# Router logits of an expert layer: float32 activations stationary, eight weight columns moving, and a routing step one pass earlier

## The chip, the cores and the metric

The kernel runs on the 8 cores of one Trainium2 chip. Each core computes one of the 8 batch elements on its own, so all cores run the same program on other data. The metric is the device time in microseconds (us) of the slowest core. Each core has engines that run side by side with instruction queues of their own: PE (matrix products; its weight loads are shown as PEld), DVE and ACT (elementwise work), POOL (elementwise work, and here it issues gathers, scatters and weight loads), SP (issues transfers). They wait for one another by semaphores.

## The reference, cut to what matters

Two layers; the second has a mixture of experts in place of the dense feed-forward part. Per core there are 2048 tokens of width 1024.

```
h = rmsnorm(x, g_ffn[i])
logits = einsum('btd,de->bte', h.astype(f32), w_router.astype(f32))   # 8 experts
top_v, top_i = top_k(logits, 2)
top_w = softmax(top_v)
gate = top_w scattered over the experts
out = sum over e of gate[..., e] * swiglu(h, w_e_gate[e], w_e_up[e], w_e_down[e])
x = x + out
```

The router's product stays in float32. Each expert computes only the tokens that chose it, so before the first expert can start, every token must know its two experts and its place in their lists.

## The kernel before

The tokens are 16 tiles of 128. The stage in question is the **route stage**, between the mixer of layer 2 and the experts. It is written by hand as one loop per engine over passes `it`, 0 to 20, with several tiles in different phases in each pass. The order on an engine is the order of the code. For tile tt:

- pass tt: PE multiplies the mixer's output by the output projection (`wout_tile_pe`, L1639, 16 matmuls of 512 columns, bf16) into one of two pairs of PSUM banks; DVE adds the residual (L1969, `add`) and so frees the pair; ACT squares and sums the row for the norm (L949 and the two lines behind it).
- pass tt+1: DVE scales the tile to the normalized float32 `h32` (L1670, two buffers); POOL casts it to bf16 (L2071) and SP stores that to DRAM for the experts' gathers.
- pass tt+2: PE transposes the tile, 8 blocks of 128x128 in float32 (L1875); ACT copies the result to `h32T` (L1917, two buffers).
- pass tt+3: PE forms the logits (L1885): 8 calls, one for each block of 128 of the 1024 features, add up in PSUM.

Four tiles make a block b (0 to 3). In the logits product the weights `wr` (128 features by 8 experts) are the stationary operand and the 128 tokens move, so the logits come as 8 partitions by 128 tokens. When a block is complete:

- pass 4b+6: DVE copies the 8x512 logits out of PSUM (L1981, `lgT`).
- pass 4b+7: PE transposes them back to tokens by experts (L1891, 4 transposes) after the product of that pass; DVE, behind `add` and the scale of that pass, copies them (L1988, `lg`) and runs a chain of small operations that ends in the mask `Mb` of the two chosen experts and the difference of their logits, `w2d`. I call these 14 operations, from `lg` to `w2d`, **part A(b)**.
- pass 4b+8: PE counts with small bf16 matmuls how many tokens chose each expert before this one (L1898 to L1901); ACT takes an exponential; DVE, behind `add` and the scale of that pass, runs **part B(b)**: the two weights and, for both choices, the row of the token in the expert's list (`ix0`, `ix1`); POOL, behind the cast of that pass, writes the entries to DRAM with 8 indirect transfers of 128 rows (L2079).

Small DVE operations wait for each other by the semaphore `rv`, whose counts are listed in `RV`. Passes 16 to 20 have no new tile. When all 32 transfers have landed, SP loads the table of the first expert, POOL gathers its tokens, PE transposes them (L2167) and the expert's matmuls begin (L2201). Weight pieces of the first expert are loaded by POOL in passes 3 and 5.

Of the kernel before, what the change touches and what calls it, by code (L numbers as in the profile page):

```python
# [223 lines left out]
def make_sems(K, es, nc):  # L224
    def ev(name, per=0):
        return Sig(es, nc, name, per, 1)
# [34 lines left out]
    s.fg, s.fs, s.fa, s.fd, s.fadd = ev("fg"), ev("fs"), ev("fa"), ev("fd"), ev("fadd")  # L261

    s.rld, s.mts, s.xq, s.h3 = dma("rld"), dma("mts"), [dma(f"xq{i}") for i in range(4)], [dma(f"h3{i}") for i in range(3)]
    s.rtc, s.rlg, s.rlt, s.rrk, s.rw, s.rv, s.cast, s.rdone = ev("rtc"), ev("rlg"), ev("rlt"), ev("rrk"), ev("rw"), ev("rv"), ev("cast"), ev("rdone")

    s.wgu, s.wdn = [dma(f"wgu{i}") for i in range(3)], [dma(f"wdn{i}") for i in range(5)]
    s.mtab, s.xs, s.ys, s.yg, s.yout = dma("mtab"), dma("xs"), [dma(f"ys{i}") for i in range(4)], [dma(f"yg{i}") for i in range(8)], dma("yout")
# [6 lines left out]
def make_tiles(K, nc):  # L274
# [113 lines left out]
    t.idx = ring("idx", 2, [128, NT], I32, 199680, 64)  # L388
    t.wr = at("wr", [128, 8, 8], F32, 199808)
    t.rt = at("rt_t", [128, 16], F32, 200064)  # L390
    t.lgT = at("lgT", [128, 512], F32, 200128)
    t.mcum = at("mcum", [128, NT + 1, NEXP], BF16, 202176)
    o = 202464
    t.r = {}
# [1439 lines left out]
def ffn_sp(K, e):  # L1834
# [17 lines left out]


RV = {n: i for i, n in enumerate((
    "lgT", "lg", "m1", "t8a", "t8b", "tma", "mk1", "lg2", "m2", "t8c", "t8d", "tmb", "mk2", "Mb", "w2d",
    "M", "d8", "mx", "mkA", "mkB", "w1", "w1r", "w2n", "W", "W2", "Ws", "u0", "me0", "u1", "me1", "slot", "s0", "lo", "s1", "ix0", "hi", "ix1", "mcs", "mcu"))}


def rv_at(b, name):

    return 1 + len(RV) * b + RV[name] + 1


def route_pe(K, e):
    s, t, ps = K.s, K.t, K.ps
    for it in range(21):
        if it < NT:
            wout_tile_pe(K, e, 1, it)
        tt = it - 2
        if 0 <= tt < NT:  # L1870
            e.wait_ge(s.hb.h, s.hb.at(tt, 3))
            if tt >= 1:
                e.wait_ge(s.rtc.h, s.rtc.at(tt - 1))
            for c in range(8):
                ins = e.transpose(K.psall[:, 2048 + c * 128:2048 + (c + 1) * 128], t.h32[tt % 2][:, TT(c)], t.cst[:, 0, :])  # L1875
            ins.then_inc(s.tr.h, 1)
        tt = it - 3
        if 0 <= tt < NT:
            e.wait_ge(s.rtc.h, s.rtc.at(tt))
            if tt == 0:  # L1880
                e.wait_ge(s.rld.h, s.rld.at(3))
            if tt % 4 == 0 and tt:
                e.wait_ge(s.rv.h, rv_at(tt // 4 - 1, "lgT"))
            for c in range(8):
                ins = e.matmul(ps[6][0:8, TT(tt % 4)], t.wr[:, c, :], t.h32T[tt % 2][:, c, :], start=(c == 0), stop=(c == 7))  # L1885
            ins.then_inc(s.rlg.h, 1)
        if it >= 7 and it % 4 == 3:
            b = (it - 7) // 4
            e.wait_ge(s.rv.h, rv_at(b, "lgT"))
            for j in range(4):  # L1890
                ins = e.transpose(ps[7][:, 32 + j * 8:40 + j * 8], t.lgT[0:8, TT(j)], t.cst[0:8, 0, 0:8])  # L1891
            ins.then_inc(s.rlt.h, 1)
        if it >= 8 and it % 4 == 0:
            b = (it - 8) // 4
            e.wait_ge(s.rv.h, rv_at(b, "Mb"))

            for j in range(4):
                e.matmul(ps[7][:, j * 8:(j + 1) * 8], t.cstb[:, 5, :], t.r["Mb"][:, j, :], start=True, stop=False)  # L1898
                for i in range(j):
                    e.matmul(ps[7][:, j * 8:(j + 1) * 8], t.onesb[:], t.r["Mb"][:, i, :], start=False, stop=False)  # L1900
                ins = e.matmul(ps[7][:, j * 8:(j + 1) * 8], t.onesb[:], t.mcum[:, b, :], start=False, stop=True)  # L1901
            ins.then_inc(s.rrk.h, 1)

    for i in range(4):
        e.matmul(ps[6][:, 0:8], t.onesb[:], t.r["Mb"][:, i, :], start=(i == 0), stop=False)
    e.matmul(ps[6][:, 0:8], t.onesb[:], t.mcum[:, 3, :], start=False, stop=True).then_inc(s.rrk.h, 1)


def route_act(K, e):
    s, t = K.s, K.t  # L1910
    for it in range(21):
        tt = it - 2
        if 0 <= tt < NT:
            e.wait_ge(s.tr.h, s.tr.at(tt, 3))
            if tt >= 2:
                e.wait_ge(s.rlg.h, s.rlg.at(tt - 2))
            e.copy(out=t.h32T[tt % 2][:], in_=K.psall[:, 2048:3072].rearrange("p (c t) -> p c t", c=8)).then_inc(s.rtc.h, 1)  # L1917
        if it < NT:
            e.wait_ge(s.radd.h, s.radd.at(it, 1))
            norm_act(K, e, t.sq1[it % 2], t.xres[:, it, :], 3, it)  # L1920
        if it >= 8 and it % 4 == 0:
            b = (it - 8) // 4
            e.wait_ge(s.rv.h, rv_at(b, "w2d"))
            w2 = t.r["w2"][:]
            e.activation(out=w2, in_=w2, func=AF.Exp).then_inc(s.rw.h, 1)


def route_dve(K, e):
    s, t, ps = K.s, K.t, K.ps
    r = t.r  # L1930
# [24 lines left out]
        e.tensor_tensor(out=r[out][:], in0=r[x][:], in1=y, op=op).then_inc(s.rv.h, 1)  # L1955

    e.memset(t.mcum[:, 0, :], 0.0).then_inc(s.rv.h, 1)
    for it in range(21):
        if it < NT:
            tt = it  # L1960
            b0 = (tt % 2) * 2
# [15 lines left out]
            scale_dve(K, e, 3, t.h32[tt % 2][:], t.xres[:, tt, :], t.gain1, tt).then_inc(s.hb.h, 1)  # L1977
        if it >= 6 and it % 4 == 2:
            b = (it - 6) // 4
            e.wait_ge(s.rlg.h, s.rlg.at(4 * b + 3))  # L1980
            e.tensor_copy(out=t.lgT[0:8, :], in_=ps[6][0:8, :]).then_inc(s.rv.h, 1)  # L1981
        if it >= 7 and it % 4 == 3:
            b = (it - 7) // 4
            if b == 0:
                e.wait_ge(s.rld.h, s.rld.at(3))
            e.wait_ge(s.rlt.h, s.rlt.at(b))
            after(b, "lg")
            e.tensor_copy(out=r["lg"][:], in_=ps[7][:, 32:64].rearrange("p (a b) -> p a b", a=4)).then_inc(s.rv.h, 1)  # L1988
            top(b, "lg", "m1", ("t8a", "t8b", "tma"), "mk1")
            after(b, "lg2")  # L1990
            e.scalar_tensor_tensor(out=r["lg2"][:], in0=r["mk1"][:], scalar=-1e30, in1=r["lg"][:], op0=ALU.mult, op1=ALU.add).then_inc(s.rv.h, 1)
            top(b, "lg2", "m2", ("t8c", "t8d", "tmb"), "mk2")
            if b:
                e.wait_ge(s.rrk.h, s.rrk.at(b - 1))
            two(b, "Mb", "Mb", "mk1", r["mk2"][:], ALU.add)
            two(b, "w2d", "w2", "m2", r["m1"][:], ALU.subtract)
        if it >= 8 and it % 4 == 0:
            b = (it - 8) // 4
            ix = slice(4 * b, 4 * b + 4)

            two(b, "M", "M", "mk1", r["mk2"][:], ALU.add)
# [51 lines left out]
def route_pool(K, e):  # L2053
    s, t, dr = K.s, K.t, K.dr

    e.wait_ge(s.mp.h, s.mp.at(95, 1))
    for it in range(21):
        if it == 3:
            first_gu(K, e, (0, 1))
        if it == 5:  # L2060
# [4 lines left out]
        if 0 <= tt < NT:  # L2065
# [3 lines left out]
            if tt >= 3:  # L2069
                e.wait_ge(s.h3[tt % 3].h, s.h3[tt % 3].at(tt // 3 - 1))  # L2070
            e.tensor_copy(out=t.hbr[tt % 3][:], in_=t.h32[tt % 2][:]).then_inc(s.cast.h, 1)  # L2071
        if it >= 8 and it % 4 == 0:
            b = (it - 8) // 4
            if b == 0:
                e.wait_ge(s.mt0.h, s.mt0.at(0))
            for q in range(2):
                e.wait_ge(s.rv.h, rv_at(b, f"ix{q}"))
                for tt in range(4 * b, 4 * b + 4):
                    e.indirect_dma_start(out=dr["mt"], out_offset=bass.IndirectOffsetOnAxis(ap=t.idx[q][:, tt:tt + 1], axis=0),  # L2079
                                         in_=t.meta[:, tt, q, :], in_offset=None).then_inc(s.mts.h, 16)  # L2080
# [616 lines left out]
```

## Time and profile before

| | |
|---|---|
| runs (us) | 4339.44, 4350.8, 4404.45; median 4350.8 |
| profiled execution | 4343.31 us; span of its slowest core 4341.7 us |
| spans of the cores | 4311.0 to 4341.7 us |
| PE, PEld | busy 3902.7 us (90%), 2325.9 us (54%) |
| DVE, ACT, POOL | busy 1531.5 us (35%), 1870.2 us (43%), 825.1 us (19%) |
| granted PE clock, mean | 0.967 |
| route stage, first L1639 to last L2079 | 2729.2 to 2861.4 us of the span |

The profile is of one execution, on the slowest core (core 3). A busy share is an average over stages with different limits, so for a change in one stage the rows of that stage count: which engine waits, and for whom, at each place. A matmul's record gives its whole latency, and records overlap; the pace is the distance between starts. The lines in the rows of the trace are those of the kernel before.

### The profile page before, as it was taken

How to read it: one execution, taken by the hardware profiler on the slowest of the kernel's cores; microseconds unless marked ns; L12 is line 12 of the kernel's file. 1: busy time of each engine (PE TensorE's matmuls, PEld its weight loads, DVE VectorE, ACT ScalarE, POOL GpSimd, SP SyncE). 2: the span in 40 equal slices, each digit the busy share in tenths (PEclk: the TensorE clock that was granted, in tenths of full speed). 3: DMA queues.
4: the chain of work that ended last, by engine and by line, in shares of the span. 5: the costliest groups of instructions: out<-in, count | busy, mean ns of one | idle time of the engine just before them, and what ended most of it. 6: DMA issues, size and time to landing. Idle time of an engine off the chain costs nothing.

```text
span 4341.7 us, 86713 instructions; the slowest of 8 cores (4311.0 to 4341.7 us)
## 1 busy us (share of the span) xinstructions
PE 3902.7 (90%) x31237; PEld 2325.9 (54%) x31237; DVE 1531.5 (35%) x3222; ACT 1870.2 (43%) x2751; POOL 825.1 (19%) x959
## 2 busy tenths in 40 slices
PE   5888888899999998988988899959989899998994
PEld 2555554444444443655545444546758667576571
DVE  4555555522422224555554422521112112111134
ACT  3688898922422113788898722311101111111112
POOL 0121222233100000021221233321211111111201
PEclk8999999999999999999999999979999999999997
DMA  5001211042573340001211132638879788787897
GB/s 134 2 14 26 45 41 39 24 75 40 160 147 96 79 92 34 9 10 29 47 45 35 38 56 34 146 70 147 158 134 163 144 148 151 142 147 138 165 191 215
DMA packets 116521, 391.73 MB, mean 90 GB/s; under 512 B 19184, under 2 KB 30960, under 8 KB 97904
## 3 DMA queue, kind: packets, MB, share of 16 engines
q0 software_dynamic: 65008, 275.09, 35.9%
q1 hardware_dynamic: 51072, 110.65, 8.0%
q8 instruction: 291, 4.77, 0.5%
q14 instruction: 150, 1.23, 0.1%
HBM read 576.98 MB, written 49.61 MB: 144 GB/s over the span
## 4 chain that ended last, share of the span: by engine, by line
PE 74%; ACT 8%; issue 7%; DMA 6%; DVE 4%; POOL 1%; DVEq 0%; SPq 0%; ACTq 0%; POOLq 0%
PE ps L2201 17%; PE ps L2223 9%; PE ps L1555 8%; PE ps L1746 7%; PE ps L763 5%; PE ps L787 4%; ACT PT L991 4%; PE ps L1569 4%; PE ps L1768 3%; PE ps L839 2%; PE ps L764 2%; PE ps L1639 2%; PE ps L805 2%; DMA yt<-yst,mtab_t 2%; PE ps L843 1%
## 5 line engine op out<-in xcount | busy, mean ns | idle before, releaser
L991 ACT ACTIVATE PT<-ps 128x1024 bf16<-128x1024 f32 x1024 | 1026.2, 1044 | 195.9 <-PE ps L764 192.0
L2201 PE MATMUL ps<-xgT,wgu_t 128*128 128x256 bf16 (+1 forms) x7168 | 852.9, 283 | 76.5 <-issue 32.4
L2201 PEld LDWEIGHTS ps<-xgT,wgu_t 128*128 128x128 bf16 x7168 | 710.6, 99 | 220.2 <-issue 82.7
L2272 ACT ACTIVATE sge<-ps 128x304 f32<-128x304 f32 x448 | 166.7, 421 | 742.9 <-PE ps L2201 731.8
L2223 PE MATMUL ps<-wdn_t,aT 128*128 128x512 bf16 x2072 | 455.5, 379 | 3.7 <-DVE yst L2313 3.7
L2337 DVE TENSOR_TENSOR aT<-ps,sge 128x304 bf16<-128x304 f32 x448 | 191.8, 469 | 636.6 <-PE ps L2201 636.6
L1555 PE MATMUL ps<-hT,wm_t 128*128 128x512 bf16 x1536 | 362.9, 379 | 0.0
L2223 PEld LDWEIGHTS ps<-wdn_t,aT 128*128 128x128 bf16 x2072 | 200.8, 98 | 240.0 <-issue 7.5
L1746 PE MATMUL ps<-hT,wf_t 128*128 128x512 bf16 x1408 | 304.7, 379 | 0.0
L1581 ACT ACTIVATE sg<-ps,vec 128x512 bf16<-128x512 f32 x192 | 131.7, 687 | 353.4 <-PE ps L1555 352.7
L1555 PEld LDWEIGHTS ps<-hT,wm_t 128*128 128x128 bf16 x1536 | 150.3, 98 | 181.3 <-issue 0.2
L1746 PEld LDWEIGHTS ps<-hT,wf_t 128*128 128x128 bf16 x1408 | 137.6, 98 | 165.0
L787 PEld LDWEIGHTS ps<-Va,PT 128*128 128x128 bf16 x4096 | 154.6, 98 | 123.3 <-issue 123.3
L787 PE MATMUL ps<-Va,PT 128*128 128x65 bf16 x4096 | 215.3, 195 | 4.9 <-DVE nd L1134 3.0
L2111 POOL DMA_DIRECT2D wgu_t<-wE x112 | 60.7, 543 | 703.8 <-PE ps L2201 703.2
L1600 DVE TENSOR_TENSOR tm<-ps,sg 128x512 f32<-128x512 f32 x128 | 88.5, 692 | 242.9 <-PE ps L1569 223.4
L2285 ACT ACTIVATE yst<-ps,mtab_t 128x512 f32<-128x512 f32 x32 | 20.5, 684 | 330.3 <-PE ps L2223 328.5
L2313 DVE TENSOR_SCALAR yst<-ps,mtab_t 128x512 f32<-128x512 f32 (+1 forms) x48 | 34.4, 745 | 343.3 <-DMA yt<-yst,mtab_t 229.0
L1768 PE MATMUL ps<-wd_t,aF 128*128 128x512 bf16 x704 | 154.2, 379 | 0.0
L763 PE MATMUL ps<-qs,kA 64*128 64x512 bf16 x256 | 98.2, 384 | 56.7 <-ACT PT L991 54.3
L1782 ACT ACTIVATE sgf<-ps 128x512 f32<-128x512 f32 x88 | 47.8, 594 | 235.5 <-PE ps L1746 235.4
L1260 DVE SCALAR_TENSOR_TENSOR Sst<-Sst,dec,ps 128x128 f32<-128x128 f32 x240 | 82.8, 345 | 185.2 <-PE ps L893 183.3
(301 smaller groups left out, 5988.9 us busy)
## 6 DMA issues: line engine op xcount, KB each, us to landing
wgu_t<-wE POOLq DMA_DIRECT2D x112, 1024.0 KB, 9.8
wdn_t<-wEd POOLq DMA_DIRECT2D x112, 512.0 KB, 7.0
wf_t<-wF POOLq DMA_DIRECT2D x22, 1024.0 KB, 8.2
ropeAt<-ropeA SPq DMA_DIRECT2D x40, 512.0 KB, 4.2
wm_t<-wM POOLq DMA_DIRECT2D x48, 384.0 KB, 4.6
xrb<-x SPq DMA_DIRECT2D x19, 512.0 KB, 5.9
xra<-x SPq DMA_DIRECT2D x16, 512.0 KB, 9.6
x<-xrb SPq DMA_DIRECT2D x16, 512.0 KB, 6.9
```

Source lines behind the costliest of these rows:

```text
L763: e.matmul(ps[b][:], lhs[0], rhs[0], start=True, stop=True)
L787: ins = e.matmul(ps[4][:, 65 * q:65 * q + 65], t.PT[sl % 3][:, TT(4 * o + q)], v[o], start=first, stop=last, skip_group_check=True)
L991: e.activation(out=t.PT[sl % 3][:], in_=src, func=AF.Exp, scale=scale).then_inc(s.ex.h, 1)
L1555: ins = e.matmul(ps[tb][:], wg[:, k, :], t.hT[:, k, TB(tb)], start=(k == 0), stop=(k == 7))
L1569: ins = e.matmul(ps[4 + tb][:], wp[:, k, :], t.yT[br][:, k, TB(tb)], start=(k == 0), stop=(k == 3))
L1581: e.activation(out=t.sg[i % 2][:], in_=ps[tb][:], func=AF.Sigmoid, bias=t.vec[l][:, col:col + 1], scale=1.0).then_inc(s.msg.h, 1)
L1746: ins = e.matmul(ps[b + 2 * v + i][:], wv[:, v, c, k, :], t.hT[:, k, TB(2 * hf + i)], start=(k == 0), stop=(k == 7))
L1768: ins = e.matmul(ps[b + half][:], t.aF[(c + 10) % 22][:, TT(tl)], t.wd[:, c, half * 512:(half + 1) * 512], start=(c == 0), stop=(c == 21))
L2201: ins = e.matmul(ps[banks[2 * v + i]][:, 0:b - a], wv[:, v, c, k, :], t.xgT[:, k, a:b], start=(k == 0), stop=(k == 7))
L2223: ins = e.matmul(ps[DN_BANKS[half][i]][:], at_cols(t, 4 * q + c, at, at + 128), wv[:, c, :], start=(q == 0 and c == 0), stop=(q == 6 and c ...
L2272: e.activation(out=t.sge[n % 3][:, 0:HALF], in_=ps[GU_BANKS[ch % 2][i]][:, 0:HALF], func=AF.Silu).then_inc(s.es.h, 1)
L2337: e.tensor_tensor(out=at_cols(t, ch, i * HALF, i * HALF + HALF), in0=ps[GU_BANKS[ch % 2][2 + i]][:, 0:HALF], in1=t.sge[n % 3][:, 0:HALF], ...
```

## The change

The operands of the logits product change places: the activations `h32T` (128 features by 128 tokens) are now the stationary operand and the 8 columns of `wr` move. The result is 128 tokens by 8 experts, as the chain on DVE wants it; the four tiles of a block stand side by side in 32 columns of one PSUM bank. The copy `lgT`, its buffer, the four transposes back and their semaphore go. `lg` is copied from that bank in pass 4b+6, directly behind the product's last tile, and part A follows it there. Part B, the counting matmuls, the exponential and the indirect transfers move from pass 4b+8 to pass 4b+7. There are 20 passes instead of 21.

```diff
             if tt % 4 == 0 and tt:
-                e.wait_ge(s.rv.h, rv_at(tt // 4 - 1, "lgT"))
+                e.wait_ge(s.rv.h, rv_at(tt // 4 - 1, "lg"))
+            col = 8 * (tt % 4)
             for c in range(8):
-                ins = e.matmul(ps[6][0:8, TT(tt % 4)], t.wr[:, c, :], t.h32T[tt % 2][:, c, :], start=(c == 0), stop=(c == 7))
+                ins = e.matmul(ps[6][:, col:col + 8], t.h32T[tt % 2][:, c, :], t.wr[:, c, :], start=(c == 0), stop=(c == 7))
             ins.then_inc(s.rlg.h, 1)
         if it >= 7 and it % 4 == 3:
             b = (it - 7) // 4
-            e.wait_ge(s.rv.h, rv_at(b, "lgT"))
-            for j in range(4):
-                ins = e.transpose(ps[7][:, 32 + j * 8:40 + j * 8], t.lgT[0:8, TT(j)], t.cst[0:8, 0, 0:8])
-            ins.then_inc(s.rlt.h, 1)
-        if it >= 8 and it % 4 == 0:
-            b = (it - 8) // 4
             e.wait_ge(s.rv.h, rv_at(b, "Mb"))
...
         if it >= 6 and it % 4 == 2:
             b = (it - 6) // 4
-            e.wait_ge(s.rlg.h, s.rlg.at(4 * b + 3))
-            e.tensor_copy(out=t.lgT[0:8, :], in_=ps[6][0:8, :]).then_inc(s.rv.h, 1)
-        if it >= 7 and it % 4 == 3:
-            b = (it - 7) // 4
             if b == 0:
                 e.wait_ge(s.rld.h, s.rld.at(3))
-            e.wait_ge(s.rlt.h, s.rlt.at(b))
+            e.wait_ge(s.rlg.h, s.rlg.at(4 * b + 3))
             after(b, "lg")
-            e.tensor_copy(out=r["lg"][:], in_=ps[7][:, 32:64].rearrange("p (a b) -> p a b", a=4)).then_inc(s.rv.h, 1)
+            e.tensor_copy(out=r["lg"][:], in_=ps[6][:, 0:32].rearrange("p (a b) -> p a b", a=4)).then_inc(s.rv.h, 1)
...
-        if it >= 8 and it % 4 == 0:
-            b = (it - 8) // 4
+        if it >= 7 and it % 4 == 3:
+            b = (it - 7) // 4
```

The last two lines stand for the same edit in the loops of ACT, DVE and POOL.

On PE, at the last output-projection tile (pass 15). Before, with `L1891` the transposes back of block 2 and `L1898` the first of its counting matmuls:

```order
L1639 MATMUL ps<-wo_t,mT 128x512 x16
L1875 MATMUL ps<-cst,h_1_215 128x128 x8
L1885 MATMUL ps<-h32T_216,wr 8x128 x8
L1891 MATMUL ps<-cst,lgT 128x8 x4
L1875 MATMUL ps<-cst,h_0_214 128x128 x8
L1885 MATMUL ps<-h32T_217,wr 8x128 x8
L1898 MATMUL ps<-r_Mb,cstb 128x8
```

The same place of the changed kernel, where the lines are L1638, L1874, L1885 and L1892:

```order
L1638 MATMUL ps<-wo_t,mT 128x512 x16
L1874 MATMUL ps<-cst,h_1_215 128x128 x8
L1885 MATMUL ps<-wr,h32T_216 128x8 x8
L1892 MATMUL ps<-r_Mb,cstb 128x8
L1895 MATMUL ps<-mcum,onesb 128x8
```

The transposes back are gone, the product is 128x8 instead of 8x128, and the counting of block 2 stands ahead of the transposes and the product of the next pass instead of behind them.

On DVE, at the seam between part A and part B of block 2. Before, `r_Mb` and the `r_w` behind it end part A(2), `h_1_215` is the scale of tile 15, and `r_M` begins part B(2):

```order
L1955 TENSOR_TENSOR r_Mb<-r_mk_230,r_mk_231 128x32 [waits rrk,rv]
L1955 TENSOR_TENSOR r_w_243<-r_m_240,r_m_239 128x4 [waits rv]
L1670 SCALAR_TENSOR_TENSOR h_1_215<-xres,ssq,gain_174 128x1024 [waits cast,nrm,tr]
L1955 TENSOR_TENSOR r_M<-r_mk_230,r_mk_231 128x32 [waits rv]
L1955 TENSOR_TENSOR r_t_229<-r_M,rt_t 128x32 [waits rv]
```

In the changed kernel, `xres` is the `add` of tile 15 and `h_0_214` the scale of tile 14:

```order
L1949 TENSOR_TENSOR r_Mb<-r_mk_229,r_mk_230 128x32 [waits rrk,rv]
L1949 TENSOR_TENSOR r_w_242<-r_m_239,r_m_238 128x4 [waits rv]
L1963 TENSOR_TENSOR xres<-xres,ps 128x1024 [waits po,d_xq3]
L1669 SCALAR_TENSOR_TENSOR h_0_214<-xres,ssq,gain_174 128x1024 [waits cast,nrm,tr]
L1949 TENSOR_TENSOR r_M<-r_mk_229,r_mk_230 128x32 [waits rv]
```

Both parts of block 2 have moved up by one tile, so that the scale of tile 15 is no longer between them. Where it went shows at the end of part B(2). Before, `mcum` is the last operation of part B(2), and part A(3) begins with the copy `r_lg`:

```order
L2034 TENSOR_REDUCE r_lg_228<-r_Mb 128x8 [waits rv]
L2036 TENSOR_TENSOR mcum<-mcum,r_lg_228 128x8 [waits rv]
L1981 COPY lgT<-ps 8x512 [waits rlg]
L1988 COPY r_lg<-ps 128x32 [waits rlt,rv]
L1943 TENSOR_REDUCE r_m_239<-r_lg 128x4 [waits rv]
```

The same place of the changed kernel:

```order
L2024 TENSOR_REDUCE r_lg_227<-r_Mb 128x8 [waits rv]
L2026 TENSOR_TENSOR mcum<-mcum,r_lg_227 128x8 [waits rv]
L1669 SCALAR_TENSOR_TENSOR h_1_215<-xres,ssq,gain_174 128x1024 [waits cast,nrm,tr]
L1978 COPY r_lg<-ps 128x32 [waits rlg,rv]
L1937 TENSOR_REDUCE r_m_238<-r_lg 128x4 [waits rv]
```

The scale of tile 15 now stands behind part B(2), and the copy `r_lg` of block 3 directly behind it.

## Rows read from the trace of the kernel before

**Rows 1.** The page, chain that ended last: shares of the span by engine and line.
```profile
PE 74%; ACT 8%; issue 7%; DMA 6%; DVE 4%; POOL 1%; DVEq 0%; SPq 0%; ACTq 0%; POOLq 0%
```
**Rows 2.** Chain in order of time, 2839 to 2890: start us, us, what.
```profile
2839.83 0.69 DVE lgT L1981
2840.65 0.40 PE ps L1891 x4
2841.21 0.20 DVE r_lg L1988
...
2851.82 0.96 POOL mt L2079
...
2860.47 3.93 DMA mt<-meta,idx
...
2879.64 1.88 PE ps L2167 x16
```
**Rows 3.** PE timeline, blocks 2 and 3: start, us, engine, line, xcount [idle<-releaser].
```profile
2819.13 3.63 PE L1639 MATMUL ps<-wo_t,mT 128*128 128x512 bf16 x16
2822.59 1.04 PE L1875 MATMUL ps<-cst,h 128*128 128x128 f32 x8
2823.56 1.91 PE L1885 MATMUL ps<-h32T,wr 128*8 128x128 f32 x16
2825.40 0.41 PE L1891 MATMUL ps<-cst,lgT 8*128 8x8 f32 x4
2826.66 1.06 PE L1875 MATMUL ps<-cst,h 128*128 128x128 f32 x8 [0.85 <-DVE h L1670]
...
2831.09 0.22 PE L1900 MATMUL ps<-r_Mb,onesb 128*128 128x8 bf16 x3
...
2832.59 1.94 PE L1875 MATMUL ps<-cst,h 128*128 128x128 f32 x8 [1.25 <-DVE h L1670]
2834.46 4.34 PE L1885 MATMUL ps<-h32T,wr 128*8 128x128 f32 x32
2840.65 0.38 PE L1891 MATMUL ps<-cst,lgT 8*128 8x8 f32 x4 [1.85 <-DVE lgT L1981]
```
**Rows 4.** PEld timeline near 157 us: weight loads of another float32 product.
```profile
157.47 0.97 PEld L864 LDWEIGHTS ps<-cst,sp 128*128 128x128 f32 x8
```
**Rows 5.** Groups by line and shape: busy us, mean ns of one, idle before.
```profile
L864 PEld LDWEIGHTS ps<-cst,sp 128*128 128x128 f32 x512 | 64.2, 197 | 1.4 <-issue 1.4
...
L1900 PE MATMUL ps<-r_Mb,onesb 128*128 128x8 bf16 x24 | 1.6, 166 | 0.0
```
**Rows 6.** DVE timeline, blocks 2 and 3: start, us, operation.
```profile
2819.30 0.68 DVE L1981 COPY lgT<-ps 8x512 f32<-8x512 f32 x1 [0.91 <-PE ps L1885]
2822.93 1.22 DVE L1969 TENSOR_TENSOR xres<-xres,ps 128x1024 f32<-128x1024 f32 x1 [2.95 <-PE ps L1639]
...
2826.33 0.18 DVE L1988 COPY r_lg<-ps 128x32 f32<-128x32 f32 x1
...
2831.04 1.28 DVE L1670 SCALAR_TENSOR_TENSOR h<-xres,ssq,gain 128x1024 f32<-128x1024 f32 x1
2832.24 0.18 DVE L1955 TENSOR_TENSOR r_M<-r_mk,r_mk 128x32 f32<-128x32 f32 x1
...
2845.36 0.19 DVE L1955 TENSOR_TENSOR r_M<-r_mk,r_mk 128x32 f32<-128x32 f32 x1
```
**Rows 7.** Granted clock by stretch (the 1.00, 0.58 or 0.50 ahead of DMA share).
```profile
2780.00:2828.00 48.00, 45.55 (x310) 27.81 (x308) 33.59 (x79) 18.44 (x37) 23.82 (x24) 1.00 0.39 78
2828.00:2832.00 4.00, 2.06 (x29) 1.50 (x26) 2.87 (x12) 1.09 (x2) 0.00 (x0) 1.00 0.41 69
2832.00:2835.00 3.00, 2.41 (x11) 1.94 (x12) 2.27 (x9) 0.33 (x1) 1.04 (x1) 0.58 0.11 30
2836.00:2842.00 6.00, 3.19 (x30) 2.40 (x28) 3.61 (x17) 0.00 (x0) 1.95 (x3) 1.00 0.35 84
```
**Rows 8.** POOL timeline, 2725 to 2842: the cast that waits for a store.
```profile
2764.62 1.04 POOL L2071 CAST hbr<-h 128x1024 bf16<-128x1024 f32 x1 [16.72 <-DMA h<-hbr]
```
**Rows 9.** DVE timeline, block 0: the scale that waits for that cast.
```profile
2765.90 1.28 DVE L1670 SCALAR_TENSOR_TENSOR h<-xres,ssq,gain 128x1024 f32<-128x1024 f32 x1 [1.60 <-POOL hbr L2071]
```

More of the change, by code:

```diff
@@ L263, in make_sems @@
     s.rld, s.mts, s.xq, s.h3 = dma("rld"), dma("mts"), [dma(f"xq{i}") for i in range(4)], [dma(f"h3{i}") for i in range(3)]
-    s.rtc, s.rlg, s.rlt, s.rrk, s.rw, s.rv, s.cast, s.rdone = ev("rtc"), ev("rlg"), ev("rlt"), ev("rrk"), ev("rw"), ev("rv"), ev("cast"), ev("rdone")
+    s.rtc, s.rlg, s.rrk, s.rw, s.rv, s.cast, s.rdone = ev("rtc"), ev("rlg"), ev("rrk"), ev("rw"), ev("rv"), ev("cast"), ev("rdone")
     s.wgu, s.wdn = [dma(f"wgu{i}") for i in range(3)], [dma(f"wdn{i}") for i in range(5)]
@@ L390, in make_tiles @@
     t.rt = at("rt_t", [128, 16], F32, 200064)
-    t.lgT = at("lgT", [128, 512], F32, 200128)
     t.mcum = at("mcum", [128, NT + 1, NEXP], BF16, 202176)
@@ L1854 @@
 RV = {n: i for i, n in enumerate((
-    "lgT", "lg", "m1", "t8a", "t8b", "tma", "mk1", "lg2", "m2", "t8c", "t8d", "tmb", "mk2", "Mb", "w2d",
+    "lg", "m1", "t8a", "t8b", "tma", "mk1", "lg2", "m2", "t8c", "t8d", "tmb", "mk2", "Mb", "w2d",
     "M", "d8", "mx", "mkA", "mkB", "w1", "w1r", "w2n", "W", "W2", "Ws", "u0", "me0", "u1", "me1", "slot", "s0", "lo", "s1", "ix0", "hi", "ix1", "mcs", "mcu"))}
@@ L1865, in route_pe @@
     s, t, ps = K.s, K.t, K.ps
-    for it in range(21):
+    for it in range(20):
         if it < NT:
@@ L1910, in route_act @@
     s, t = K.s, K.t
-    for it in range(21):
+    for it in range(20):
         tt = it - 2
@@ L1957, in route_dve @@
     e.memset(t.mcum[:, 0, :], 0.0).then_inc(s.rv.h, 1)
-    for it in range(21):
+    for it in range(20):
         if it < NT:
@@ L1996, in route_dve @@
             two(b, "w2d", "w2", "m2", r["m1"][:], ALU.subtract)
-        if it >= 8 and it % 4 == 0:
-            b = (it - 8) // 4
+        if it >= 7 and it % 4 == 3:
+            b = (it - 7) // 4
             ix = slice(4 * b, 4 * b + 4)
@@ L2056, in route_pool @@
     e.wait_ge(s.mp.h, s.mp.at(95, 1))
-    for it in range(21):
+    for it in range(20):
         if it == 3:
@@ L2071, in route_pool @@
             e.tensor_copy(out=t.hbr[tt % 3][:], in_=t.h32[tt % 2][:]).then_inc(s.cast.h, 1)
-        if it >= 8 and it % 4 == 0:
-            b = (it - 8) // 4
+        if it >= 7 and it % 4 == 3:
+            b = (it - 7) // 4
             if b == 0:
```

## Prediction

> **What bounds the kernel now.** I read the page first. Its chain that ended last is 74% PE [rows 1], but that is an average over stages, so I read the route stage by itself: the chain in order of time, then the timelines of PE, DVE and POOL. The end of the stage is a chain without slack [rows 2]: DVE copies `lgT`, PE transposes it back, DVE runs part A(3) and part B(3), POOL issues eight indirect transfers from 2851.82, the last lands 3.93 us after 2860.47, and PE has the first expert's tokens at 2879.64. From 2841.21, when `lg` of block 3 is copied, to 2879.64 nothing changes in the code but line numbers. Whatever moves that copy moves the end of the kernel by as much, since from there each core's experts follow. So the whole question is: **when is `lg` of block 3 copied, compared with 2841.21?**
>
> Ahead of the end, the stage is a stream of tiles. PE hardly idles there (its 0.85 and 1.25 us in rows 3 are waits for a scale from DVE, about one such wait a block), and DVE has idle time, 2.95 us at one place [rows 6]. A tile is 3.46 us of output projection (2819.13 to 2822.59), 0.97 us of transposes (to 2823.56) and 1.84 us of product (to 2825.40) [rows 3], 6.27 in all.
>
> **The product itself.** Each float32 call is two records: x16 for 8 calls [rows 3]. Before, a record loads 8 columns and moves 128: 1.84 / 16 = 0.115 us. Now it loads 128 columns and moves 8. No row shows this shape. The nearest row has the same kind of load, a float32 activation tile of 128 columns in a true product, with 128 moving: x8 loads in 0.97 us [rows 4]. With 0.197 us for the last one alone [rows 5], the pace is (0.97 - 0.20) / 7 = 0.11 us. There load and movement overlap, and either could be the one that sets 0.11. The lower bound is the transpose back, also float32 with a load of 128 columns and 8 moving, but one record per call: (0.41 - 0.20) / 3 = 0.07 us [rows 3]. The upper bound is load and movement one after the other at the pace of before and a few ns: 0.12. I take **0.11**, since that row is a true product: 16 x 0.11 = 1.77 us, a gain of 0.07 us per tile. With 0.07 it would be 1.12, and the gain 0.72.
>
> The bf16 matmuls of the counting have the same shape, 128 columns loaded and 8 moved, and a pace of (0.22 - 0.17) / 2 = 0.025 us (x3 at 2831.09 in rows 3, the latency in rows 5). One might price the product by them, 16 x 0.025 = 0.4 us. The Trainium skill speaks against that (TensorE: Matmul & The Clock Gate, section on weight-path perf modes): the fast weight load needs 128 columns and an input that is not float32. By its rule for a plain load, columns divided by 1.2 ns, a record costs 107 ns and the product 1.71 us, an estimate of that page. The sum here goes by the row with 0.11.
>
> **What goes.** The transposes back, 0.35 us of PE per block (four in 0.41 with the last one's latency [rows 3]), and the `lgT` copy, 0.68 us of DVE [rows 6]. In blocks 0 to 2 DVE has that time idle. In block 3 both lie on the chain: from 2839.83 to 2841.21, **1.38 us** [rows 2], go.
>
> **What moves.** In the stream, let P be the end of the product of tile 4b+3. Part A now starts at P and takes 4.15 us (2841.21 [rows 2] to 2845.36 [rows 6]) to 4.71 (2826.33 to 2831.04 [rows 6], where a cast on POOL ran beside it). The `add` of the next tile, ready at P + 3.8 (2822.93 against 2819.13), starts up to 0.9 late, but its bank pair is asked for only two tiles on. Then come `add` 1.14, a scale 1.2, part B, `add`, scale: 7.6 us for part B (2832.24 to 2839.83 [rows 6, 2]). The scale of tile 4b+7 is ready at P + 4.4 + 2.34 + 7.6 + 2.34 + 0.25 = P + 16.9. PE wants it at P + 2 x 6.20 + 0.36 for the counting (from 2825.40 the transposes back take as long) + 3.46 = P + 16.2. So PE waits some 0.7 us once a block, as it waits today (0.85 in block 2, rows 3). The stream gains 0.35 + 4 x 0.07 = 0.6 us a block at most, in two blocks ahead of tile 11. What is gained in the first six tiles is lost: the scale at 2765.90 waits for a cast, and that for a store that the weight loads hold up until 2764.62 [rows 8, 9]; transfers keep their time. I take **0.5 us** earlier for the product of tile 11, with 1.5 either way, because the waits in it are differences of large numbers. POOL's transfers move too: its cast now stands behind them instead of ahead in that pass, and a scale two tiles on waits for that cast. Seven steps from 2851.82 to 2860.47 are 1.24 us each [rows 2], so eight are 9.9 us, with a cast of 1.04 [rows 8] about 11, and DVE gets there about two tiles, 12.4 us, later: hidden, with about 1 us to spare.
>
> **The end.** Part A(2) starts at 2819.3 - 0.5 = 2818.8 (the time of `lgT` in rows 6). Add 4.4 for part A(2): 2823.2. The `add` of tile 15 and the scale of tile 14, 2.34: 2825.5. Part B(2), 7.6: 2833.1. This is 6.7 us earlier than today's 2839.8. But the scale of tile 15, today ahead of part B(2) at 2831.04 [rows 6], is now behind it: 1.2, done at 2834.3, and PE starts the transposes of tile 15 at 2834.6 instead of 2832.59. Behind them on PE stand the products of tiles 14 and 15. Today these 6.2 us (2832.59 to 2838.8 [rows 3]) run beside part B(2) and cost nothing; now their cover is gone and DVE waits for all of them. They are slow, because PE has idled and the granted clock has fallen to 0.58 in that stretch, back to 1.00 after it [rows 7]: the transposes take 1.87 instead of 0.97 and the first products are slow. Now PE idles longer ahead of them, some 6 us instead of two times 1.3. With the same mix: 1.87 + 4.34. With both products at half clock: 1.87 + 4 x 1.77 = 9.0. I take 7.1, nearer to the measured mix, so `lg` is copied at 2834.6 + 7.1 + 0.2 = **2841.9**, against 2841.21.
>
> **The sum:** 0.7 us later. The profiled execution took 4343.31 us, with it 4344.0. The median of the runs shown, 4350.8, stands 7.5 us above that execution and 4339.44 stands 3.9 below; the three have a mean of 4344.5. I predict **4345**. The difference is a hundredth of what could be told: a measurement of this kernel tells a change of some 2%, 87 us, from none.
>
> **The rivals.**
> - *Cheap load.* The record costs 0.07. The stream gains up to 0.6 more per tile, but DVE then has 9.4 + 4.4 + 7.6 us of work per block plus casts beside it, so PE would wait for the scales: I give it 1 us in the stream and 1.4 at the end (32 records by 0.04). About 2.5 us earlier than my sum: 4342. For it: the transpose back has the shape. Against: one record per call, not two, so it is another kind of pass.
> - *DVE or POOL late in every block.* The two parts now stand closer behind each other, and the spare of 0.7 and 1 us is small. If the scale comes 2 us later in each of three blocks, 4351. For it: PE already waits for scales. Against: DVE idles 2.95 us once a block even in rows 6.
> - *The clock falls in the whole stage* (slower than before). At present it is at 1.00 through the stream, 2780 to 2828, where PE is busy 45.55 of 48 us [rows 7], and PE moves 128 columns in every product record. Now the products move 8, which leaves 3.46 of 6.2 us per tile with long movement, and the transposes. If PE counted as idle in between and got half its clock, 16 tiles x 6.2 us would be added: 99 us, 4443, 2.3% slower. It decides once nearly the whole stage falls. For it: 0.58 at 2832, right behind 4 us with 2.06 us of PE work. Against: those 2.06 us are mostly transposes and products, and the output projection lies in every tile of the stream. The Trainium skill (same page, Part 1) says that the default is throttled and that activity releases the throttle; whether loads with 8 moving columns are activity, no run here shows yet.
> - *The exposed tail is half as long again* at half clock, 9.0 instead of 7.1: `lg` at 2843.8, 2.6 us later than today, 4346. It belongs to my forecast and is its far side.
>
> **How the numbers follow.** My forecast, between 2.5 us earlier and 4 later: 0.80. Cheap load: 0.11. Late in every block: 0.06. Clock: 0.02. Something that gains 87 us: 0.01, as no wait of that size lies in the stage but the gather's, which stays. Nearly all cases lie within 10 us of each other, less than the runs shown differ, so the range is that of the runs: 4334 to 4362. Faster by over 2%: 0.01; within 2%: 0.97; slower by over 2%: 0.02.
>
> **What would show it.** The product's 16 records should take 1.7 to 1.85 us in the stream; 1.1 is the cheap load. On DVE, part B(2) should end near 2833, the scale of tile 15 should follow it, and ahead of the last `r_lg` copy there should be a wait for PE of 6 to 9 us where today there is 0.71. The granted clock should stay at 1.00 to about 2825 and be 0.5 where the transposes of tile 15 begin. The prediction is wrong if the stage from the first output projection to the last indirect transfer, 132 us today, changes by more than 5 us.

## The result and the profile after

The changed kernel is slower by a quarter of a per cent: the ratio of its time to that of the kernel before is **1.0027, 95% interval 1.0016 to 1.0038**, some 7 to 16 us. The medians of 20 runs each are 4354.6 and 4342.09 us; executions in which the cores of one die were held back (up to 4.8 ms) stand in these medians and not in the ratio. Repeated (run e1) the ratio was again 1.0027, interval 1.0010 to 1.0043. The predicted range, 4334 to 4362 us, holds the median, and "within 2%" holds too. But I had placed the change at 0.7 us, and it costs at least ten times that.

The page of the profiled execution (core 2 is now the slowest) hardly shows it. Its span lies below that of before:

```profile
span 4340.5 us, 86171 instructions; the slowest of 8 cores (4310.8 to 4340.5 us)
PE 3864.8 (89%) x30779; PEld 2333.5 (54%) x31165; DVE 1527.8 (35%) x3218; ACT 1869.0 (43%) x2751; POOL 827.0 (19%) x959
PE 72%; ACT 8%; issue 8%; DMA 7%; DVE 4%; POOL 1%; DVEq 0%; SPq 0%; ACTq 0%; POOLq 0%
```

The last line answers to rows 1. One execution differs from the next by as much as the effect, and the maximum over eight cores blurs it further. So from here on I measure the **route stage**: on each core, from the first record of the logits product to the start of the last indirect transfer of POOL, as a mean over the eight cores. In the kernel before it is 120.6 us and, executed again (e7), 120.4; in the changed kernel 126.4 and 127.4 (e1). This is 6 to 7 us, seen in every repetition.

Where they go is seen on the core of the rows of before, core 3. PE, timeline (start, us, engine, line, form, count, and in brackets idle time and who ended it):

```profile
2736.70 1.85 PE L1885 MATMUL ps<-wr,h32T 128*128 128x8 f32 x16
2738.41 3.61 PE L1638 MATMUL ps<-wo_t,mT 128*128 128x512 bf16 x16
...
2773.68 1.06 PE L1874 MATMUL ps<-cst,h 128*128 128x128 f32 x8 [1.17 <-issue]
2774.58 2.00 PE L1885 MATMUL ps<-wr,h32T 128*128 128x8 f32 x16
2776.44 5.13 PE L1638 MATMUL ps<-wo_t,mT 128*128 128x512 bf16 x16
...
2802.41 1.06 PE L1874 MATMUL ps<-cst,h 128*128 128x128 f32 x8 [2.20 <-DVE h L1669]
2803.31 3.30 PE L1885 MATMUL ps<-wr,h32T 128*128 128x8 f32 x16
2806.47 5.47 PE L1638 MATMUL ps<-wo_t,mT 128*128 128x512 bf16 x16
2811.78 0.49 PE L1874 MATMUL ps<-cst,h 128*128 128x128 f32 x3
2813.50 0.27 PE L1874 MATMUL ps<-cst,h 128*128 128x128 f32 x1 [1.23 <-issue]
2814.24 0.64 PE L1874 MATMUL ps<-cst,h 128*128 128x128 f32 x4 [0.48 <-issue]
...
2816.43 5.30 PE L1638 MATMUL ps<-wo_t,mT 128*128 128x512 bf16 x16
2821.56 1.04 PE L1874 MATMUL ps<-cst,h 128*128 128x128 f32 x8
...
2833.40 1.94 PE L1874 MATMUL ps<-cst,h 128*128 128x128 f32 x8 [6.07 <-DVE h L1669]
2835.13 6.83 PE L1885 MATMUL ps<-wr,h32T 128*128 128x8 f32 x32
```

Three things are to be seen, against rows 3. The product in the stream is what I said: its 16 records take 1.71 us (2736.70 to 2738.41), 1.84 before. But behind a wait of 2.20 us its records last 3.30 instead of 1.85, and the output projection behind them 5.47 instead of 3.6; two more projections take 5.13 and 5.30. At the end, all 32 product records are slow, 6.83 us against 4.34. The same core by stretches, with the granted clock as the number after the busy times (0.91, 1.00, 0.76, 0.65, 0.50), answers to rows 7:

```profile
2760.00:2780.00 20.00, 18.84 (x129) 12.67 (x128) 12.74 (x35) 7.97 (x16) 8.45 (x9) 0.91 0.84 168
2780.00:2800.00 20.00, 19.96 (x142) 13.46 (x139) 13.03 (x43) 6.42 (x12) 5.29 (x6) 1.00 0.15 54
2800.00:2820.00 20.00, 16.10 (x75) 10.04 (x75) 9.03 (x15) 6.79 (x14) 10.42 (x11) 0.76 0.12 41
2820.00:2843.00 23.00, 15.89 (x109) 14.88 (x107) 9.53 (x33) 4.68 (x8) 10.56 (x10) 0.65 0.05 14
2843.00:2860.00 17.00, 0.65 (x19) 0.59 (x19) 7.36 (x42) 0.21 (x1) 4.86 (x6) 0.50 0.19 50
```

Before, this core ran the whole stream, to 2832, at 1.00 [rows 7]. Now it drops to half clock, 1.2 instead of 2.4 GHz, three times before the end. And on DVE, at the end of part B(2), where rows 6 have the seam:

```profile
2831.26 0.17 DVE L2026 TENSOR_TENSOR mcum<-mcum,r_lg 128x8 bf16<-128x8 bf16 x1
2831.86 1.28 DVE L1669 SCALAR_TENSOR_TENSOR h<-xres,ssq,gain 128x1024 f32<-128x1024 f32 x1 [0.43 <-issue]
2843.23 0.19 DVE L1978 COPY r_lg<-ps 128x32 f32<-128x32 f32 x1 [10.09 <-PE ps L1885]
```

Part B(2), then the scale of tile 15, then 10.09 us in which DVE does nothing. Before, DVE waited 0.71 us for the transposes back in that place:

```profile
2841.21 0.19 DVE L1988 COPY r_lg<-ps 128x32 f32<-128x32 f32 x1 [0.71 <-PE ps L1891]
```

One more wait is new, and core 3 does not show it. On core 0, DVE comes to part A(0) 4 us behind the end of its product, as the scale ahead of it waits for POOL's cast; PE stands still ahead of the counting until the mask `Mb` is there, and the output projection behind it is slow:

```profile
2761.93 1.28 DVE L1669 SCALAR_TENSOR_TENSOR h<-xres,ssq,gain 128x1024 f32<-128x1024 f32 x1 [3.85 <-POOL hbr L2061]
2763.14 0.18 DVE L1978 COPY r_lg<-ps 128x32 f32<-128x32 f32 x1
...
2768.48 0.17 PE L1892 MATMUL ps<-r_Mb,cstb 128*128 128x8 bf16 x1 [2.25 <-DVE r_Mb L1949]
...
2768.85 5.03 PE L1638 MATMUL ps<-wo_t,mT 128*128 128x512 bf16 x16
```

As a mean over the cores this wait takes 1.3 us of the stream, and 1.5 in e1; the kernel before has none.

For the stage, as a mean over the eight cores:

| mean over cores, us | stage | first product to last record of the output projection | from there to transposes of tile 15 | transposes of tile 15 and last two products, to the start of the last record | half clock within the stream |
|---|---|---|---|---|---|
| before, and again (e7) | 120.6, 120.4 | 80.7, 80.0 | 11.1, 11.3 | 5.9, 6.1 | 1.3, 1.3 |
| changed, and again (e1) | 126.4, 127.4 | 85.0, 85.1 | 13.1, 13.8 | 8.2, 8.2 | 13.7, 13.2 |

The last column is the time, between the first product record and the last record of the output projection, in which the trace has the granted clock at 0.5.

### The profile page after: what moved, and what is told of

It is laid out like the page before. It is cut to its first block, busy times and chain, and to the rows that moved or that the text cites. A ratio compares the mean times of both kernels' runs of the same rounds, so it can differ in the third digit from the quotient of the medians.

```text
span 4340.5 us, 86171 instructions; the slowest of 8 cores (4310.8 to 4340.5 us)
## 1 busy us (share of the span) xinstructions
PE 3864.8 (89%) x30779; PEld 2333.5 (54%) x31165; DVE 1527.8 (35%) x3218; ACT 1869.0 (43%) x2751; POOL 827.0 (19%) x959
## 4 chain that ended last, share of the span: by engine, by line
PE 72%; ACT 8%; issue 8%; DMA 7%; DVE 4%; POOL 1%; DVEq 0%; SPq 0%; ACTq 0%; POOLq 0%
PE ps L2191 17%; PE ps L2213 9%; PE ps L1554 7%; PE ps L1745 7%; PE ps L762 4%; PE ps L786 4%; ACT PT L990 4%; PE ps L1568 4%; PE ps L1767 3%; PE ps L838 2%; PE ps L763 2%; DMA yt<-yst,mtab_t 2%; PE ps L804 2%; DMA wgu_t<-wE 2%; PE ps L842 1%
## 5 line engine op out<-in xcount | busy, mean ns | idle before, releaser
L2213 PE MATMUL ps<-wdn_t,aT 128*128 128x512 bf16 x1965 | 438.5, 379 | 6.0 <-DVE yst L2303 3.4
```

The source lines that it names most:

```text
L2213: ins = e.matmul(ps[DN_BANKS[half][i]][:], at_cols(t, 4 * q + c, at, at + 128), wv[:, c, :], start=(q == 0 and c == 0), stop=(q == 6 and c ...
```

## The experiments

**The theories.** CLOCK: a product that moves 8 columns instead of 128 leaves PE with so little to do that the clock falls at waits that it used to survive. ORDER: part A and part B, one pass earlier, make PE wait for scales, and at the end uncover its last work; the clock merely follows the waits. The changed kernel was run again:

> The changed kernel once more, beside the others on the same chip. The measure of the route stage is, here and below, the time from the first record of the logits product to the last indirect transfer of POOL, as a mean over the eight cores of the profiled execution: 120.6 us before, 126.4 us in the changed kernel. Both theories: 125 to 128 us, and 5 to 15 us more than before in the whole.

Stage 127.4 us, ratio 1.0027, as expected.

**e2, 128 columns moved in the changed kernel.** The router's 8 columns are read 16 times over. Pace and loads stay, and so does the order. Only the movement differs.

```diff
-                ins = e.matmul(ps[6][:, col:col + 8], t.h32T[tt % 2][:, c, :], t.wr[:, c, :], start=(c == 0), stop=(c == 7))
+                ins = e.matmul(ps[6][:, TT(tt % 4)], t.h32T[tt % 2][:, c, :], t.wr[:, c, :].unsqueeze(1).to_broadcast([128, 16, 8]), start=(c == 0), stop=(c == 7))
...
-            e.tensor_copy(out=r["lg"][:], in_=ps[6][:, 0:32].rearrange("p (a b) -> p a b", a=4)).then_inc(s.rv.h, 1)
+            e.tensor_copy(out=r["lg"][:], in_=ps[6].rearrange("p (a b) -> p a b", a=4)[:, :, 0:8]).then_inc(s.rv.h, 1)
```

> The changed kernel, but each product record moves 128 columns, the 8 router columns repeated 16 times; the loads of 128 columns and the order stay, and lg is copied from the first 8 of each 128. Theory CLOCK (the clock falls because products that move 8 columns leave PE with too little to do): the two or three falls to half clock per core in the stream vanish, the last 32 product records take 4 to 5 us instead of 6.8, the stage shrinks from 126.4 to 121 to 123 us, and the whole by 3 to 6 us. Rival ORDER (the stage is longer because part B now stands ahead of the scale, and any fall of the clock only follows from PE's waits): the falls stay, stage 125 to 128 us.

Measured: stage 124.5 us, half clock in the stream 3.8 us instead of 13.7, last transposes and products 6.5 us instead of 8.2. Its times were too few for a ratio, so the 3 to 6 us less that I expected of the whole are not shown. The PE timeline of core 0 has a wait of the same length as the one above:

```profile
2817.15 1.06 PE L1874 MATMUL ps<-cst,h 128*128 128x128 f32 x8 [2.18 <-DVE h L1669]
2818.05 1.95 PE L1884 MATMUL ps<-wr,h32T 128*128 128x128 f32 x16
2819.84 3.61 PE L1638 MATMUL ps<-wo_t,mT 128*128 128x512 bf16 x16
```

2.18 us of idling, and behind them the product at full speed and 3.61 us of output projection, against 5.47 behind 2.20 us in the changed kernel. One pair could be luck, and waits of 2.5 us were followed by falls here too; the table behind e11 counts them over all cores. With the half clock gone from 13.7 to 3.8 us, CLOCK is a cause. But only 2 to 3 of the 6 to 7 us came back, less than I expected, so it is not the only one.

**e3 and e9, the swap with the passes of before.** The operands exchanged, no transposes back, but part A in pass 4b+7, and part B, the counting, the exponential and the transfers in pass 4b+8.

```diff
-    for it in range(20):
+    for it in range(21):
...
-        if it >= 7 and it % 4 == 3:
-            b = (it - 7) // 4
+        if it >= 8 and it % 4 == 0:
+            b = (it - 8) // 4
...
             e.tensor_copy(out=r["lg"][:], in_=ps[6][:, 0:32].rearrange("p (a b) -> p a b", a=4)).then_inc(s.rv.h, 1)
+        if it >= 7 and it % 4 == 3:
+            b = (it - 7) // 4
             top(b, "lg", "m1", ("t8a", "t8b", "tma"), "mk1")
```

The first two edits stand in all of the engines' loops.

> Operands exchanged and no transposes back, but part A stays in pass 4b+7 and part B, the counting, the exponential and the indirect transfers in pass 4b+8, as before; only the small copy of lg stands where the copy of lgT stood. Theory CLOCK: the clock falls in the stream as in the changed kernel, stage 122 to 126 us. Rival ORDER: no more falls than before, stage 118 to 120 us, a little under the kernel before (0.35 us per block and 1.4 us at the end less).

> The swap with the passes of before once more, since its first round left too few undisturbed times. Stage 120 to 123 us with 8 to 12 us of the stream at half clock and the last transposes and products at 8.2 us, as in its first execution (121.3, 11.1, 8.2); as a whole 0 to 6 us slower than before. If the clock were not a cause it would be level with before or faster.

Stage 121.3 and 119.3 us, half clock in the stream 11.1 and 8.5 us, last transposes and products 8.2 us both times. The first had too few times for a ratio; the second gave 1.0007, interval 0.9994 to 1.0020, no difference. The same kernel differs by 2.0 us of stage between two executions, so less than that is not read from a single one. Most of the loss is gone with the old passes, so ORDER is a cause. But the clock falls without it as well, which ORDER had excluded. PE, core 0 of e9, behind a wait for a scale that the kernel before has too, though at most 2.4 us long there:

```profile
2789.13 1.10 PE L1874 MATMUL ps<-cst,h 128*128 128x128 f32 x8 [3.19 <-DVE h L1669]
2790.03 3.42 PE L1885 MATMUL ps<-wr,h32T 128*128 128x8 f32 x16
2793.31 5.35 PE L1638 MATMUL ps<-wo_t,mT 128*128 128x512 bf16 x16
...
2817.89 1.06 PE L1874 MATMUL ps<-cst,h 128*128 128x128 f32 x8 [0.79 <-DVE h L1669]
2818.79 1.85 PE L1885 MATMUL ps<-wr,h32T 128*128 128x8 f32 x16
2820.49 5.30 PE L1638 MATMUL ps<-wo_t,mT 128*128 128x512 bf16 x16
```

The second one is the sharper case: an idle time of 0.79 us, shorter than the 0.85 in rows 3, behind which core 3 of the kernel before kept its clock for nearly 6 us more, and yet the projection behind it takes 5.30. So the length of the idle time alone does not decide.

**e4, the order alone.** The old product, with weights stationary, with its copy `lgT` and transposes back, in the passes of the changed kernel; the transposes back move to pass 4b+6 too.

```diff
-        if it >= 7 and it % 4 == 3:
-            b = (it - 7) // 4
+        if it >= 6 and it % 4 == 2:
+            b = (it - 6) // 4
             e.wait_ge(s.rv.h, rv_at(b, "lgT"))
...
-        if it >= 8 and it % 4 == 0:
-            b = (it - 8) // 4
+        if it >= 7 and it % 4 == 3:
+            b = (it - 7) // 4
```

> The old product with weights stationary and its lgT copy and transposes back, but all of it, and part A, in pass 4b+6, part B and the counting in pass 4b+7, the order of the changed kernel. PE waits for the copy once a block, 1.3 us, so 4 us come on top that neither theory is about. Theory CLOCK: no falls in the stream beyond those of before, the last products at the old mix of 4 to 5 us, stage 122 to 125 us. Rival ORDER: everything that the changed kernel loses and these 4 us, 129 to 131 us, with the falls of the changed kernel.

Stage 131.0 us, half clock in the stream 8.1 us, last transposes and products 6.1. Ratio 1.0019, interval 1.0006 to 1.0032. The time is what ORDER said, but it does not test the order by itself: PE waits for the copy for 8.8 us in the stream, not for the 4 that I had allowed, and its idle time there is 9.7 us, against 5.8 in the changed kernel. The clock is between the two theories. With 128 moving columns and the longer waits it falls as often as in the changed kernel, 17 times over the eight cores, but for 8.1 instead of 13.7 us, and the last products have the mix of before (core 0):

```profile
2840.57 1.94 PE L1875 MATMUL ps<-cst,h 128*128 128x128 f32 x8 [5.56 <-DVE h L1670]
2842.44 4.95 PE L1885 MATMUL ps<-h32T,wr 128*8 128x128 f32 x32
```

4.95 us for the 32 records behind an idle time of 5.56, where the changed kernel takes 6.83 behind 6.07. So those 1.9 us go with the 8 columns, not with the wait; e2 agrees, with 4.76 us behind 5.97 on core 3.

**e5, swap, old passes, 128 columns moved.** The edits of e2 and e3 together.

> Operands exchanged with the passes of before, and each product record moves 128 columns (the 8 router columns repeated 16 times). So far: in the swap with 8 columns and the old passes PE spent 11.1 us of the stream at half clock (mean over cores, before 1.3) and the stage took 121.3 us; repeating the columns in the changed kernel cut 13.7 to 3.8 us and the stage from 126.4 to 124.5. CLOCK as one of two causes: under 4 us at half clock in the stream, last products 5 to 7 us instead of 8.2, stage 118 to 120 us, as or under the 120.6 of before. If the clock only follows the waits: 121 us with 11 us at half clock.

Stage **118.1 us**, half clock 1.3 us as before the change, last transposes and products 5.0. This is 2.4 us under the kernel before, about what the removed copy and transposes should give. Moving 16 times as many columns made the stage 1 to 3 us shorter (121.3 and 119.3 to 118.1). The granted clock between the first and the last product record, core 0, with the stretch read off each kernel's own records, for before, changed, e9 and e5 in this order:

```profile
2745.50:2844.90 99.40, 89.77 (x605) 55.94 (x614) 59.79 (x139) 36.07 (x70) 35.56 (x36) 0.97 0.65 130
```
```profile
2739.30:2847.50 108.20, 95.82 (x604) 69.62 (x602) 57.42 (x141) 36.06 (x70) 42.93 (x44) 0.85 0.56 112
```
```profile
2743.70:2843.30 99.60, 93.06 (x603) 67.28 (x602) 58.24 (x141) 36.07 (x70) 36.57 (x38) 0.89 0.62 125
```
```profile
2749.40:2846.50 97.10, 87.18 (x595) 64.14 (x602) 57.18 (x132) 36.07 (x70) 36.20 (x36) 0.96 0.62 127
```

0.97, 0.85, 0.89 and 0.96. As a whole, though, e5 gave a ratio of 1.0013, interval 0.9999 to 1.0027: no faster than before.

**e6, part B alone put back.** The changed kernel with part B on DVE and the transfers on POOL in pass 4b+8; part A, the counting and the exponential stay early. The loops of DVE and POOL have 21 passes again.

```diff
-        if it >= 7 and it % 4 == 3:
-            b = (it - 7) // 4
+        if it >= 8 and it % 4 == 0:
+            b = (it - 8) // 4
```

> The changed kernel with part B on DVE and the indirect transfers on POOL back in pass 4b+8, behind the scale of that pass; part A, the counting and the exponential stay early. ORDER as a cause (part B ahead of the scale of the next tile holds PE up once a block, and at the end leaves the last transposes and products without cover): stage 119 to 122 us instead of 126.4, from the last output projection to the transposes of tile 15 10 us instead of 13.1. If it were part A ahead of the residual's add that holds PE up, the stage stays at 125 to 127. CLOCK alone would give no change either.

Stage 122.7 us, ratio 1.0019 (1.0007 to 1.0031). Some 4 us of the stage come back, a little less than ORDER gave, 3.3 of them in the stream. From the last output projection to the transposes of tile 15 it is 12.2 us, not the 10 that I had named, and the cores disagree: 9.9 on cores 0 to 3 and 14.5 on the others, with stages from 114.0 to 134.4 us. Why, I do not know. The clock still falls, 9.0 us. In the stream, PE's waits for scales shrink from 3.8 to 1.4 us a core (idle times without a releaser grow from 0.5 to 1.4), so part B is what makes the scales late. Part A and the counting are not free either: the wait for the mask stays, 1.6 us, and it is gone only with the old passes (e3, e9).

**e7, the kernel before again.**

> The kernel before once more, for the spread of the stage between executions. Every theory takes 120.6 us as its stage: 119 to 122.5 us as a mean over cores, 0 to 3 us of the stream at half clock, last transposes and products 5.5 to 6.5 us.

120.4, 1.3 and 6.1 us: the reference stands to a few tenths, while a kernel with falls varies more (121.3 and 119.3 for the same one).

**e8, part B back and 128 columns.**

> Both at once: part B back in pass 4b+8 and 128 moving columns. If clock and order are the two causes and add up, this is the shortest stage, 117 to 119.5 us, 7 to 9 us under the changed kernel, and the whole stands level with the kernel before or up to 3 us under it. If they are one cause, it equals the better of the two alone.

Stage 117.6 us, 8.8 under the changed kernel. That is 3 us more than e2 and e6 gave one by one (1.9 and 3.7), as the columns are worth 5.1 here (122.7 - 117.6). Ratio 1.0015, interval 0.9986 to 1.0043, undecided.

**e10 and e11, the cover at the end.** The changed kernel, with the scale of tile 15 ahead of part B(2) on DVE; e11 has 128 moving columns in addition.

```diff
-        tt = it - 1
-        if 0 <= tt < NT:
+        for tt in {15: (14, 15), 16: ()}.get(it, (it - 1,)):
+            if not 0 <= tt < NT:
+                continue
```

> The changed kernel, but the scale of tile 15 stands ahead of part B(2) on DVE, as before the change; all else stays. COVER (at the end the transposes of tile 15 and the products of tiles 14 and 15 have lost the part B(2) that hid them): from the last output projection to the transposes of tile 15 6 to 8 us instead of 13 to 14, the 8.2 us behind them run beside part B(2), stage 120.5 to 123 us, 4 to 6 us less. Rival: the end costs little and the loss is in the stream, stage 125 to 127.

> The same with 128 moving columns. Clock and cover as two causes: 118 to 120.5 us of stage, below the 124.5 of the wide kernel by 4 to 6 us, last transposes and products 4.3 to 6.5 us. As a whole level with before, within 5 us.

e10: from the last output projection to the transposes of tile 15 8.7 us instead of 13.1 and 13.8 (I had expected 6 to 8), stage 122.3 us instead of 126.4 and 127.4, the stream nearly unchanged at 84.1; ratio 1.0017 (1.0004 to 1.0030). One moved scale gives back 4 to 5 us. On PE of core 2 the last tiles now stand close together:

```profile
2828.78 1.06 PE L1874 MATMUL ps<-cst,h 128*128 128x128 f32 x8 [0.90 <-DVE h L1669]
2829.68 1.86 PE L1885 MATMUL ps<-wr,h32T 128*128 128x8 f32 x16
2831.40 1.95 PE L1874 MATMUL ps<-cst,h 128*128 128x128 f32 x8
2833.14 6.83 PE L1885 MATMUL ps<-wr,h32T 128*128 128x8 f32 x32
```

Even without a wait ahead of the transposes, the two products take 6.83 us: they run at half clock though PE did not stand still, and behind the last output projection only transposes, products and counting are left. e11: stage 117.1 us, last transposes and products 4.4 us, so with 128 columns the same 32 records run at full clock. Both are better than expected, but the whole is not: its ratio is 1.0026 (1.0002 to 1.0049), where I had said level with before, within 5 us.

**The runs side by side.** The stream is here the time between the first product record and the last record of the output projection. Idle times of PE (over 0.15 us) and half clock are means over the cores; falls are counted over all eight.

| kernel | PE idle in the stream, us | of it for the mask | falls of the clock | half clock, us |
|---|---|---|---|---|
| before, again (e7) | 4.1, 3.5 | 0, 0 | 3, 3 | 1.3, 1.3 |
| changed, again (e1) | 5.8, 6.5 | 1.3, 1.5 | 17, 17 | 13.7, 13.2 |
| e2, changed, 128 columns | 6.8 | 1.6 | 9 | 3.8 |
| e3, e9, old passes | 4.3, 3.8 | 0.1, 0 | 13, 13 | 11.1, 8.5 |
| e5, old passes, 128 columns | 5.2 | 0.2 | 3 | 1.3 |
| e6, part B back | 4.9 | 1.6 | 15 | 9.0 |
| e8, part B back, 128 columns | 4.3 | 0.9 | 7 | 3.4 |
| e10, scale first | 5.5 | 1.6 | 16 | 12.4 |
| e11, scale first, 128 columns | 5.8 | 1.3 | 10 | 4.3 |

In each of the four pairs (changed and e2, e3 or e9 and e5, e6 and e8, e10 and e11) the 128 columns take away falls, and in three of them PE idles longer, not less. That is what separates the clock from the waits.

No version beats the kernel before: the shortest stage (e11, 3.4 us under it) goes with a ratio above 1, and e5, e8 and e9 are undecided.

**What stays open.** The causes are shown for the stage. For the whole kernel they explain the loss in good part, not in full. In e1 the mean over cores of the spans rose by 7.8 us, with 7 us of stage, but the slowest core's time by 11.8: the slowest cores lost more than the mean. And in e5, e8 and e11 the stage is shorter than before by 2.4 to 3.4 us and the whole is not; their spans, as a mean over the cores, are 0.6, 0.2 and 3.4 us longer. From the last indirect transfer to the end, the profiled executions take 1454 to 1463 us as a mean over the cores, a spread as large as the effect. Each kernel has one profiled execution for some ten timed ones, and I have found no place behind the stage where the rest is.

## Why the prediction was wrong

Point by point, in core 3's times; before and after are counted from the first product record (2744.88 and 2736.70).

- **The product's price** held: 0.11 us a record, 1.71 us for the 16 against 1.77 predicted. The cheap load (0.07) is out. The operands save 0.13 us per tile in the product, and 0.10 in the transposes ahead of it (0.87 us between starts, 0.97 before), which I had not counted.
- **The stream** failed, and with it the sum: "I take **0.5 us** earlier for the product of tile 11". The last output projection starts 79.7 us after the first product (2816.43 - 2736.70), before 74.3 (2819.13 - 2744.88): 5.5 us later. I had worked out waits for scales of 0.7 us a block; they are 1.17 and 2.20 us (the view puts the first down to issue, but the scale ended 0.25 us ahead of the transposes). Beyond that, each fall of the clock costs 1.5 to 1.9 us per output projection (5.13, 5.30 and 5.47 against 3.6) and up to 1.5 for a product. Two more idle times, 1.7 us in the middle of one tile's transposes, have no releaser in the trace. I had priced both the gain and the waits at full clock. And I gave the counting 0.36 us of PE and no wait: on five of the eight cores the mask comes later than that, by up to 2.3 us (core 0 above). I had part A start at the end of the product, and there DVE was not free.
- **The clock** was my third rival, but as all or nothing: half clock in the whole stage, 99 us, chance 0.02. The middle was missing, where it falls behind ordinary waits and comes back. That costs 1 to 5 us of stage (e2 against e1, e5 against e3 and e9, e8 against e6, e11 against e10). The argument against it, that the output projection lies in every tile, keeps the clock from staying down, not from falling.
- **The end** had the right mechanism and a size too small. The scale behind part B(2), the lost cover and the idle DVE are there: 10.09 us of waiting against the 6 to 9 that I named. From the last output projection to the start of the transposes of tile 15 it is 17.0 us on core 3 (2833.40 - 2816.43), 13.5 before, 16.0 predicted. From there to the copy of `lg` 9.8, before 8.6, predicted 7.3: "I take 7.1" for the transposes and products was mis-sized, they took 1.7 and 6.8 us. Another 1.3 us pass on this core before the copy; as a mean over the cores it is 0.5. I had given the far end, 9.0, and called it the far side of my forecast; the row for it [rows 3, 7] was of products that move 128 columns. e10 shows that the cover is worth 4 to 5 us of stage.
- **The sum** for this core: 5.5 + 3.5 + 1.2 = 10.2 us, against 0.7. Over the cores 6 to 7. My own sign was the stage from the first output projection to the last transfer, 132 us, with 5 us as the limit: on this core it is 142.3. The other sign, full clock to about 2825, failed as well.
- **POOL and the rest** held: POOL's transfers hold nothing up in every block, and from the copy of `lg` to the last transfer it is 19.2 us, 19.3 before (over the cores 19.4 and 20.1). Of the rival that had DVE late in every block the direction is seen, but not the size: PE idles about 2 us more in the whole stream, not 2 us in each block.

## What to carry to other kernels

A product's price is not only its own time: exchanging operands so that few columns move cost nothing here in the records themselves, but PE no longer kept full clock through the waits around them, and the bill came with the next large matmuls. When an edit moves a long chain on one engine ahead of a short operation that another engine waits for, look at every engine that waits for either, and find the last such operation of the loop: in the steady state the tiles behind it cover a part of it, at the end nothing does. And where a sum of small gains at full clock meets waits of a microsecond or two, work out both at half clock as well before calling the result even.

## What I had not expected of the hardware

Two idle times of PE of the same length, 2.20 and 2.18 us, had different consequences: with 8 moving columns in the products the following output projection took 5.47 us, with 128 it took 3.61. Products of 16 float32 records with loads of 128 columns take 1.71 us with 8 moving columns and 1.79 us with 128 (2818.05 to 2819.84), so the movement is nearly free in time; what it changes is the clock. The Trainium skill (TensorE: Matmul & The Clock Gate, Part 1) says that activity releases the throttle; the runs agree in this: with the same loads and the same order, the streams fell to half clock 13 to 17 times over the eight cores with 8 moving columns, and 3 to 10 times with 128. The 32 last records took 6.8 us on every core of every profiled execution whose products moved 8 columns.
